# Gate stage of a two-block transformer kernel: token halves joined in one matmul, first gate and up block taken per token tile

**Trace summary.** How to read it: one execution, slowest core, us unless ns; L and a number is a source line. 1 busy time by engine, 2 the same in 40 slices (tenths; PEclk the granted TensorE clock), 3 DMA queues, 4 the chain that set the end, 5 groups by cost and what they waited for, 6 DMA issues and landing times.

```text
span 1107.4 us, 16049 instructions
## 1 busy us (share of the span) xinstructions
PE 1016.8 (92%) x6560; PEld 911.3 (82%) x6560; DVE 673.4 (61%) x1204; ACT 445.8 (40%) x699; POOL 48.0 (4%) x70
## 2 busy tenths in 40 slices
PE   6999887999999899986999999969998859999997
PEld 5877667999988798764999998859776649999986
DVE  3656456777764665546677775557677455556543
ACT  3445423333332345533433333345456354333332
POOL 5100000000000110001000000010000000000000
PEclk9999998999999999998999999989999989999999
DMA  8643028989755454303999885365331027666551
GB/s 275 227 144 114 1 55 237 278 258 275 267 204 169 143 185 139 115 1 89 281 281 263 258 277 188 119 181 173 115 115 39 1 76 190 182 178 178 188 190 38
DMA packets 191705, 185.09 MB, mean 167 GB/s; under 512 B 7130, under 2 KB 161013, under 8 KB 191632
## 3 DMA queue, kind: packets, MB, share of 16 engines
q1 hardware_dynamic: 188576, 175.85, 51.7%
q0 software_dynamic: 2768, 7.87, 2.4%
q10 hardware_dynamic: 288, 0.33, 0.1%
HBM read 182.97 MB, written 1.06 MB: 166 GB/s over the span
## 4 chain that ended last, share of the span: by engine, by line
PE 78%; DVE 12%; ACT 5%; issue 2%; DMA 1%; POOL 1%; SPq 0%; DVEq 0%; POOLq 0%; ACTq 0%
PE ps L996 15%; PE ps L1037 11%; PE ps L1038 11%; PE ps L1039 11%; PE ps L1368 5%; PE ps L974 4%; PE ps L976 4%; PE ps L975 4%; DVE wl L1735 3%; PE ps L1083 2%; ACT wh L1490 2%; PE ps L1105 1%; ACT probs L1514 1%; DMA raw<-in_w_in 1%; DVE probs L1948 1%
## 5 line engine op out<-in xcount | busy, mean ns | idle before, releaser
L1735 DVE TENSOR_TENSOR wl<-raw,wh 128x2048 fp32r<-128x2048 f32 (+5 forms) x147 | 319.7, 2177 | 213.3 <-ACT wh L1490 213.2
L1490 ACT ACTIVATE wh<-raw 128x2048 fp32r<-128x2048 f32 (+5 forms) x147 | 268.2, 1824 | 438.6 <-PE ps L1039 246.8
L1037 PE MATMUL ps<-xh,wh 128*128 128x256 f32 x1056 | 302.8, 287 | 3.3 <-DVE xl L1753 2.0
L1038 PE MATMUL ps<-xl,wh 128*128 128x256 f32 x1056 | 301.6, 286 | 0.0
L1039 PE MATMUL ps<-xh,wl 128*128 128x256 f32 x1056 | 301.4, 285 | 0.0
L1037 PEld LDWEIGHTS ps<-xh,wh 128*128 128x128 f32 x1056 | 205.7, 195 | 4.4 <-issue 4.4
L1038 PEld LDWEIGHTS ps<-xl,wh 128*128 128x128 f32 x1056 | 205.7, 195 | 0.0
L1039 PEld LDWEIGHTS ps<-xh,wl 128*128 128x128 f32 x1056 | 205.6, 195 | 0.0
L974 PE MATMUL ps<-wh,xh 128*128 128x384 f32 (+5 forms) x268 | 99.4, 371 | 14.7 <-DVE wl L1735 9.0
L975 PE MATMUL ps<-wl,xh 128*128 128x384 f32 (+5 forms) x268 | 93.2, 348 | 0.0
L976 PE MATMUL ps<-wh,xl 128*128 128x384 f32 (+5 forms) x268 | 93.1, 347 | 0.0
(11 more groups left out here) (265 smaller groups left out, 1204.0 us busy)
## 6 DMA issues: line engine op xcount, KB each, us to landing
raw<-in_w_down SPq DMA_DIRECT2D x33, 1024.0 KB, 5.0
adaw<-in_w_ada SPq DMA_DIRECT2D x24, 1024.0 KB, 7.1
raw<-in_w_gate SPq DMA_DIRECT2D x44, 512.0 KB, 4.4
raw<-in_w_up SPq DMA_DIRECT2D x44, 512.0 KB, 5.7
raw<-in_w_gate_up SPq DMA_DIRECT2D x44, 512.0 KB, 5.1
raw<-in_w_in SPq DMA_DIRECT2D x12, 768.0 KB, 4.6
raw<-in_w_in SPq DMA_DIRECT2D x8, 1024.0 KB, 5.2
raw<-in_w_o SPq DMA_DIRECT2D x8, 1024.0 KB, 5.0
```

Source lines behind the costliest of these rows:

```text
L1037: mm(o, a[:, v, k, :], xh[:, k, :], start=k == 0, stop=False)
L1038: mm(o, a[:, v, k, :], xl[:, k, :], start=False, stop=False)
L1490: me.go(activation(wh[:, m % NW, 0:n], raw[:, ITEM[item] % NRAW, 0:n], ACT.Copy), wh_ready)
L1735: me.go(V.tensor_tensor(wl[:, m % NW, 0:n], raw[:, ITEM[item] % NRAW, 0:n], wh[:, m % NW, 0:n].bitcast(F32), ALU.subtract), wl_ready)
```

**Old kernel.**

- time, median of 3 runs: 1105.29 us (1104.9 to 1106.61)
- the profiled execution's own time, and its span: 1109.17 us, 1107.4 us
- TensorE busy (matmul): 1016.8 us, 92% of the span
- TensorE weight loads: 911.3 us, 82%
- VectorE, ScalarE busy: 673.4 us (61%), 445.8 us (40%)
- chain that ended last: TensorE 78%, VectorE 12%, ScalarE 5%
- of it, the three gate and up matmuls (L1037, L1038, L1039): 11% each
- of it, the down matmuls (L996): 15%
- mean granted TensorE clock: 0.971
- gate stages, first to last start of L1037: 174.1 to 306.3, 525.7 to 657.9, 912.8 to 1040.9 us

**Task.**

```python
# first block, twice; the second block has the same core with an RMS norm, a modulation and a residual
h = layer_norm(DEEPNORM_ALPHA * x + heads @ w_o, ln1_g, ln1_b)
ffn = (jax.nn.silu(h @ w_gate) * (h @ w_up)) @ w_down      # FF_DIM = 2816
x = layer_norm(DEEPNORM_ALPHA * h + ffn, ln2_g, ln2_b)
# second block: vectors that scale and shift its rows
mod = (c_act @ w_ada[l] + b_ada[l])                        # w_ada is 1024 x 6144
```

**Modification.**

`xh` and `xl` become the two halves of one tensor `xhl`. For each slice `k` of a gate or up block, the upper weights go against both halves in one matmul of 512 columns, and the lower weights against `xh` in one of 256: two matmuls with two weight loads where there were three. The upper-by-lower product so lies in columns 256 to 511 of a bank of its own; gate and up take a bank each, two blocks fill the four banks. ScalarE copies those columns out (`crossed`), VectorE adds columns 0 to 255, ScalarE takes SiLU, VectorE multiplies, ScalarE makes `gh`, VectorE `gl`. The first block is done for tile 0 first (matmuls of 256 and 128 columns), then tile 1 is transposed, then the block is done for tile 1. The sums over `w_ada` are spread in another way: fewer in the gate blocks, more in the first blocks of `dn`.

```diff
-ADA_LOAD = {2 * m + 4: m for m in range(12)}
-ADA_GU = {4 * n + 6: n for n in range(4)}
-ADA_DN = {1: 4, 5: 5}
+ADA_OPS = [0] + [1 + (i % 3 == 0) for i in range(1, 22)] + [4, 4, 4, 3, 3, 2]
+ADA_AT = [i for i, n in enumerate(ADA_OPS) for _ in range(n)]
+ADA_LOAD = {ADA_AT[4 * m - 5] + 6 if m > 1 else 2 * m + 4: m for m in range(12)}
+ADA_GU = {8: 0, 14: 1, 19: 2}
+ADA_DN = {2: 3, 4: 4, 7: 5}
...
-            put(("gu", L, i), 4 + i % 4, "dve")
+            for v in range(2):
+                put(("gu", L, i, v), 4 + 2 * (i % 2) + v, "dve")
...
-        xh = sb("xh", [P, KC, S], F32R)
-        xl = sb("xl", [P, KC, S], F32R)
+        xhl = sb("xhl", [P, 2, KC, S], F32R)
+        xh, xl = xhl[:, 0], xhl[:, 1]
...
# TensorE
-                    bank = claim(("gu", L, i))
                     for v in range(2):
-                        o = ps[:, bank, v * S:(v + 1) * S]
-                        for k in range(KC):
-                            if i == 0 and v == 0 and k % 4 == 0:
-                                columns_ready("hT", L, 0, k // 4)
-                                columns_ready("hT", L, 1, k // 4)
-                            mm(o, a[:, v, k, :], xh[:, k, :], start=k == 0, stop=False)
-                            mm(o, a[:, v, k, :], xl[:, k, :], start=False, stop=False)
-                            ins = mm(o, b[:, v, k, :], xh[:, k, :], start=False, stop=k == KC - 1)
-                    fill(ins, ("gu", L, i))
+                        claim(("gu", L, i, v))
+                    for t in range(TT) if i == 0 else (None,):
+                        if t:
+                            mid_columns(L, 1)
+                        n = S if t is None else P
+                        c = slice((t or 0) * P, (t or 0) * P + n)
+                        for v in range(2):
+                            o = ps[:, U.bank["gu", L, i, v], :].rearrange("p (c n) -> p c n", c=2)[:, :, c]
+                            for k in range(KC):
+                                if t is not None and v == 0 and k % 4 == 0:
+                                    columns_ready("hT", L, t, k // 4)
+                                if k == KC - 1:
+                                    mm(o[:, 0, :], b[:, v, k, :], xh[:, k, c], start=False, stop=False)
+                                ins = mm(o, a[:, v, k, :], xhl[:, :, k, c], start=k == 0, stop=k == KC - 1)
+                                if k < KC - 1:
+                                    mm(o[:, 0, :], b[:, v, k, :], xh[:, k, c], start=False, stop=False)
+                            if t != 0:
+                                fill(ins, ("gu", L, i, v))
...
-                mid_columns(L, 1)
                 ffn(L)
...
# ScalarE
+            def crossed(L, i, v):
+                key = ("gu", L, i, v)
+                wait_full(act, key)
+                me.go(activation((gsilu, gated)[v][:, i % 4, :], ps[:, U.bank[key], S:2 * S], ACT.Copy), cross_ready)
...
+                    crossed(L, i, 0)
+                    wait_done(act, ("gu", L, i, 0))
+                    me.go(activation(gsilu[:, i % 4, :], gsilu[:, i % 4, :], ACT.Silu), silu_ready)
+                    crossed(L, i, 1)
                     feed(split, ("gu", L, i), ("gu", "dn"))
-                    key = ("gu", L, i)
-                    wait_full(act, key)
-                    me.go(activation(gsilu[:, i % 4, :], ps[:, U.bank[key], 0:S], ACT.Silu), silu_ready)
+                    act.wait_ge(product_ready, NGU * L + i + 1)
+                    me.go(activation(gh[:, i, :], gated[:, i % 4, :], ACT.Copy), upper_ready)
...
# VectorE
-                    feed(split, ("gu", L, i), ("gu", "dn"))
-                    key = ("gu", L, i)
-                    dve.wait_ge(silu_ready, NGU * L + i + 1)
-                    g = gated[:, i % 4, :]
-                    me.empty(V.tensor_tensor(g, gsilu[:, i % 4, :], ps[:, U.bank[key], S:2 * S], ALU.mult), key)
...
-                    me.go(V.tensor_copy(gh[:, i, :], g))
...
+                    for v, o in enumerate((gsilu[:, i % 4, :], gated[:, i % 4, :])):
+                        key = ("gu", L, i, v)
+                        dve.wait_ge(cross_ready, 2 * (NGU * L + i) + v + 1)
+                        me.empty(V.tensor_tensor(o, ps[:, U.bank[key], 0:S], o, ALU.add), key)
+                    me.settle()
+                    dve.wait_ge(silu_ready, NGU * L + i + 1)
+                    me.go(V.tensor_tensor(gated[:, i % 4, :], gsilu[:, i % 4, :], gated[:, i % 4, :], ALU.mult), product_ready)
+                    if L < 2:
+                        modulations(L, i)
+                    feed(split, ("gu", L, i), ("gu", "dn"))
+                    dve.wait_ge(upper_ready, NGU * L + i + 1)
+                    me.go(V.tensor_tensor(gl[:, i, :], gated[:, i % 4, :], gh[:, i, :].bitcast(F32), ALU.subtract), gated_ready)
```

More of the change, by code:

```diff
@@ L419, in ffn @@
         if L < 2:
-            put(("ada", ADA_Q[L][4]), 6, "dve")
-            put(("ada", ADA_Q[L][5]), 7, "dve")
+            for n in range(3):
+                put(("ada", ADA_Q[L][3 + n]), 5 + n, "dve")
         product_turned("d", L, "xT" if L < 2 else None, L + 1, "act" if L == 1 else "dve")
@@ L575, in released @@
     if k == "gu":
-        return ("full", item)
+        return ("full", (*item, 1))
     if k == "wo" and item[2] == KC // 2 - 1:
@@ L730, in program @@
         landed = [sem(f"landed{i}") for i in range(NRAW)]
-        wh_ready, wl_ready, cols_ready, silu_ready, gated_ready = (
-            sem(n) for n in ("wh_ready", "wl_ready", "cols_ready", "silu_ready", "gated_ready"))
+        wh_ready, wl_ready, cols_ready, silu_ready, cross_ready, product_ready, upper_ready, gated_ready = (
+            sem(n) for n in ("wh_ready", "wl_ready", "cols_ready", "silu_ready", "cross_ready", "product_ready", "upper_ready", "gated_ready"))
         s_cst, s_const, s_vec, s_bias_out, s_bias_in, s_out = (sem(n) for n in ("s_cst", "s_const", "s_vec", "s_bias_out", "s_bias_in", "s_out"))
@@ L1782, in _, with modulations @@
             partial = [None]
+            def modulations(L, at_item):
+                for o in range(len(ADA_AT)):
+                    if ADA_AT[o] == at_item:
+                        modulation(L, o // 2, o % 2)
             def modulation(L, u, n):
@@ L1804, in ffn @@
                 for i in range(NGU):
-                    feed(split, ("gu", L, i), ("gu", "dn"))
-                    key = ("gu", L, i)
-                    dve.wait_ge(silu_ready, NGU * L + i + 1)
-                    g = gated[:, i % 4, :]
-                    me.empty(V.tensor_tensor(g, gsilu[:, i % 4, :], ps[:, U.bank[key], S:2 * S], ALU.mult), key)
[L1810 to L1813, removed]
-                    me.go(V.tensor_copy(gh[:, i, :], g))
[L1815 to L1819, removed]
                     if L < 2 and i - 2 in ADA_GU:
                         ada(ADA_Q[L][ADA_GU[i - 2]])
+                    for v, o in enumerate((gsilu[:, i % 4, :], gated[:, i % 4, :])):
[10 more added lines that the diff above has]
+                    me.go(V.tensor_tensor(gl[:, i, :], gated[:, i % 4, :], gh[:, i, :].bitcast(F32), ALU.subtract), gated_ready)
                 for i in range(FC // 2 - NW):
                     feed(split, ("dn", L, i), "dn")
[L1824 to L1828, removed]
+                    if L < 2:
+                        modulations(L, NGU + i)
+                    if L < 2 and i in (3, 5):
+                        ada(ADA_Q[L][3 + (i == 5)])
                 if L < 2:
```

**Forecast.** TensorE was taken as the limit in the gate stage. Joining 10 us plus the start 12 less 1 in the down stage gave 21 us saved, so 1084 us, range 1070 to 1098.

**Outcome.** The edit saved 1.6% of the run time.

The changed kernel takes 1088.19 us, median of 4 runs (1087.57 to 1090.9); the kernel before took 1105.88 us beside it. The ratio is 0.9836, with a 95% interval of 0.9814 to 0.9857: 17.7 us less. The profiled execution took 1088.07 us; its span is 1086.3 us.

The account below looks back on a forecast made before the run.

Parts of the forecast that it names:

- the two main parts: Gate stages: joining the matmuls, 10 us saved, and the new order at each stage's start, 12 us saved in three layers.
- Joining: Gate stage blocks: joining saves what a matmul costs beyond its columns, at most 13 to 18 us over 63 blocks, counted 10.
- The saving of a block: Gate stage: 48 matmuls take 5.7 us, 16 pairs 5.4 us, so some 0.2 to 0.3 us saved a block.
- the price of a matmul of 512 columns: TensorE: about 219 ns each, from 58 us by 265 matmuls; one of 256 columns about 118 ns.
- The cut for the loop between ScalarE and VectorE: Gate blocks: a loop of an estimated 5.5 us, hardly under TensorE's period, lowers joining's 13 to 18 us to 10.
- the forecast's case for slower: Gate stages: loop of 6.1 us a block loses some 23 us, start gives back 12, about 1117 us; slower 0.09.
- The start: Start of each gate stage: tile 0's half fills part of TensorE's 6.19 us idle, 3 to 5 us less a layer, 12 in three.
- a price that the prediction left open: Start of gate stage: matmuls of 128 columns, cost shown by no row, could take part of the start's gain.
- The down stage: Down stage: more modulation work on VectorE, busy 32 of 58 us there, counted as 1 us lost.

**Why the prediction was right in direction and total, and where its parts were off.**

The main cause: in the gate stage TensorE is the limit before and after, and two matmuls with two weight loads in place of three shorten a block from 5.76 to 5.64 us. With the joining alone undone a block took 5.76 us again, and the kernel 1098.83 us instead of 1088.19, of which 7.5 us lie in the gate stages by the traces. The second cause is the order at the start of the stage: with the old order put back the wait of 6.19 us for tile 1's norm returned, the traces parted by 6.1 us there, and the kernel took 1097.36 us.

- **21 us less were forecast, 17.7 measured (1088.19 us against 1084).** Direction and mechanism hold, and the total came near, but that is partly luck: the two main parts were forecast at 22 us and measured 13.6 by the traces, and some 4 us came in from elsewhere, 2.8 of which are named below.
- **Joining, forecast at 10 us after a cut from 13 to 18, measured 7.5.** The saving of a block was put at 0.2 to 0.3 us and is 0.12. The step that failed is the price of a matmul of 512 columns: 219 ns, from 265 matmuls in 58 us of the down stage. That count held 16 small ones, the reductions of `w_ada` of one column. In the down stage `wh` starts 5.44 us apart for 24 matmuls, 227 ns each, and beside one of 256 columns it takes 232. And 256 columns take 120 ns, not 118: of the 169 matmuls that a row gives for 20 us, three had begun before. So the distance between two marks is a better rate than a count.
- **The cut for the loop between ScalarE and VectorE was wrong.** The new order ties the two engines into a loop each block (copy out, make `wh` and `wl`, add, SiLU), and the forecast took a part off the gain because this loop is hardly shorter than TensorE's block. Its length was well estimated: 5.5 us forecast, 5.52 in the trace with one step of the `w_ada` sums, 5.96 with two. But it cost nothing: with the sums over `w_ada` at their old places, two steps in every block, TensorE's half block stayed at 2.82 us and the kernel took 1088.05 us. In that run `wh` fell behind the changed kernel by 3.0 us over the stage. A longer loop takes its toll only when the three slots of weights ahead are used up; 22 blocks at an estimated difference of 0.15 us don't do that. By the same argument the forecast's case for slower, a loop of 6.1 us a block, was priced too high at 23 us; no run had so long a loop, so this is not shown.
- **The start, forecast at 3 to 5 us a layer, 12 in all, measured 6.1.** The forecast let tile 0's half of the first block fill TensorE's idle time before tile 1 is normed. That came as forecast: the wait fell from 6.19 to 1.87 us. What was missed is that tile 1's half runs at half clock again. Between tile 0's last matmul at 165.7 us and tile 1's first at 169.98 TensorE ran only eight transposes, the granted clock then was 0.50 (1.2 of 2.4 GHz), and the half took 6.6 us. With matmuls of no use in the gap the clock stayed at 1.00 and the half took 3.7 us; in three layers that was 7.2 us by the trace. The Trainium skill says in "TensorE: Matmul & The Clock Gate", Part 4: PE-mode transpose, that transposes don't count as activity for the clock in the way matmuls do. The trace is in line with that: the eight transposes in the gap took 1.09 us, full speed (with the old order put back they took 1.97 at half), and the matmuls behind them ran at half. No run tells their part from that of the idle time around them.
- **Half a block also costs more than half.** At full clock a pair of 256 and 128 columns takes 0.23 us, a price that the prediction left open. That is hardly less than two matmuls of 256 columns (0.24), so the 128 columns gain next to nothing. The weight loads of these pairs start 0.11 to 0.12 us apart whichever matmul they belong to, and the reductions of `w_ada`, matmuls of one column with weights of 128, start 0.11 us apart as well. So the weight loads seem to set the pace; no run here changed the weights alone, so this is not shown. The Trainium skill, same page, section LDWEIGHTS, puts a weight load at its columns over 1.2 GHz, an estimated 107 ns for 128. The pace of 0.115 us a matmul is 8 ns above that.
- **The down stage, forecast at 1 us lost to VectorE's added steps, lost 1 us in each of the first two layers for another reason:** one reduction of `w_ada` was moved there from the gate stage (0.9 us each, where it costs the same), so that nothing is lost in sum. VectorE's added steps cost nothing that shows. Not foreseen: a wait of 0.8 us at the start of each of the first two down stages, for VectorE's copy of a reduction, is gone, and 1.2 us came in at the turns between layers.

Undoing the joining cost 10.6 us in the medians and 7.5 in the traces' gate stages, the old order 9.2 and 6.1; some 3 us of each remain open. They lie in attention stages and turns between layers where the kernels have the same instructions, and where the granted clock falls to 0.5 in one profile and not, or elsewhere, in another. One profile a kernel doesn't tell whether that is chance or follows from when the stages begin.

**What to carry to other kernels.**

Take the rate of a stream from two marks a known number of matmuls apart, not from a count that may hold other instructions or ones begun before the stretch. Take the marks on the engine itself, or on one that waits for it: an engine that is catching up shows its own rate. Where a stage is bound by one engine, a helper loop that is a few per cent longer is harmless for as long as the buffers ahead last; reckon the lag over the whole stage against them before taking it off a gain. When work is moved into a gap to hide a wait, look at what TensorE does until the next matmul: here a gap with only eight transposes in it was followed by half the clock, and filling it was worth as much again by the trace (7.2 us) as the move itself (6.1 us), though the median fell by only 3.3.

**What the runs showed of the hardware that was not expected.**

A pair of matmuls of 256 and 128 columns, each with weights of its own, takes 0.23 us at full clock, nearly as much as two of 256 (0.24); at half clock it takes 0.43. Before the change weight loads filled all of a stretch of 20.00 us in the gate stage, and after it 17.55 of 20.00. In the attention stages the granted clock falls to a half at other places in each profile, and such a stage took up to 2.7 us longer than in the changed kernel's profile.
